# Wide and narrow slab products of a two-block transformer, reordered in runs over two k-tiles

## The edit

The loop over k-tiles of a chunk goes in steps of two. The wide products of both k-tiles come first, then their narrow products: four wide, then four narrow. A chunk of three k-tiles makes one run of two k-tiles and one of a single k-tile. The wait for a single k-tile of the activations (`ready`, in a few slabs) stands ahead of that k-tile's wide products as before. `start` and `stop` fall on the same products.

```diff
--- before.py
+++ after.py
@@ -584,24 +584,28 @@
 
 
             pe.wait_ge(lo_ready, G + 1)
-            for k in range(kt):
-                if ready is not None:
-                    pe.wait_ge(h_ready, ready + k + 1)
-                start, stop = first and k == 0, last and k == kt - 1
-                for b in range(2):
-                    if tok:
-                        pe.matmul(ps[:, s, b, :], acts[:, k0 + k, 0, b * P:(b + 1) * P],
-                                  split[:, slot, k, :, :].rearrange("p h n -> p (h n)"), start=start, stop=False)
-                    else:
-                        pe.matmul(ps[:, s, b, :], split[:, slot, k, 0, b * P:(b + 1) * P],
-                                  acts[:, k0 + k, :, :].rearrange("p h t -> p (h t)"), start=start, stop=False)
-                for b in range(2):
-                    if tok:
-                        mm = pe.matmul(ps[:, s, b, 0:SLAB], acts[:, k0 + k, 1, b * P:(b + 1) * P],
-                                       split[:, slot, k, 0, :], start=False, stop=stop)
-                    else:
-                        mm = pe.matmul(ps[:, s, b, 0:T], split[:, slot, k, 1, b * P:(b + 1) * P],
-                                       acts[:, k0 + k, 0, :], start=False, stop=stop)
+            for k2 in range(0, kt, 2):
+                ks = range(k2, min(k2 + 2, kt))
+                for k in ks:
+                    if ready is not None:
+                        pe.wait_ge(h_ready, ready + k + 1)
+                    for b in range(2):
+                        if tok:
+                            pe.matmul(ps[:, s, b, :], acts[:, k0 + k, 0, b * P:(b + 1) * P],
+                                      split[:, slot, k, :, :].rearrange("p h n -> p (h n)"),
+                                      start=first and k == 0, stop=False)
+                        else:
+                            pe.matmul(ps[:, s, b, :], split[:, slot, k, 0, b * P:(b + 1) * P],
+                                      acts[:, k0 + k, :, :].rearrange("p h t -> p (h t)"),
+                                      start=first and k == 0, stop=False)
+                for k in ks:
+                    for b in range(2):
+                        if tok:
+                            mm = pe.matmul(ps[:, s, b, 0:SLAB], acts[:, k0 + k, 1, b * P:(b + 1) * P],
+                                           split[:, slot, k, 0, :], start=False, stop=last and k == kt - 1)
+                        else:
+                            mm = pe.matmul(ps[:, s, b, 0:T], split[:, slot, k, 1, b * P:(b + 1) * P],
+                                           acts[:, k0 + k, 0, :], start=False, stop=last and k == kt - 1)
             mm.then_inc(chunk_used, 1)
 
         offset = [HALF_SLABS]
```

## The computation

```python
mod = silu(c) @ w_ada + b_ada
proj = modulate(rmsnorm(x, g_norm_mix), sh1, sc1) @ w_in          # 2048 x 3072
...
x = x + gt1 * (concat([y_lru, y_pool]) @ w_out)                   # 2048 x 2048
f = (silu(h @ w_ffn_gate) * (h @ w_ffn_up)) @ w_ffn_down          # width 5632
x = x + gt2 * f
...
proj = rmsnorm_2(x, attn_norm_w) @ w_in_2                         # 2048 x 11264
merged = sigmoid(g_ret) * (o_ret @ w_ret_up) + sigmoid(g_moba) * (o_moba @ w_moba_up)
x = x + merged @ w_out_2
x = x + (silu(a) * b) @ w_ffn_down_2                              # a, b: convolved halves of h2 @ w_ffn_up_2
return rmsnorm_2(x, final_norm_w)
```

## Baseline

| what | value |
|---|---|
| time before, median of 3 | 2561.42 us (2560.34 to 2562.47) |
| profiled execution, its own time | 2559.11 us |
| its span in the profile | 2556.9 us |
| TensorE matmul busy | 2505.9 us (98%), 14500 products |
| TensorE weight load busy | 2143.5 us (84%), 14500 loads |
| VectorE busy | 1824.1 us (71%) |
| ScalarE busy | 1185.4 us (46%) |
| mean granted TensorE clock | 0.991 |

### Its profile

One profiled execution on the slowest core, in us unless ns is written; L12 is line 12 of the kernel. 1 busy time (PEld: TensorE's weight loads), 2 busy tenths in 40 slices (PEclk: granted clock), 3 DMA queues, 4 the chain that ended last, 5 costly groups with the idle time before them and its releaser, 6 DMA issues.

```text
span 2556.9 us, 39644 instructions
## 1 busy us (share of the span) xinstructions
PE 2505.9 (98%) x14500; PEld 2143.5 (84%) x14500; DVE 1824.1 (71%) x2346; ACT 1185.4 (46%) x1454; POOL 17.5 (1%) x52
## 2 busy tenths in 40 slices
PE   5999999999999999999999999999999999999998
PEld 1677888888888888888888888888888888888887
DVE  3478988997556655688685665676788668875886
ACT  2355444544444444554444554445544444444443
POOL 0000000000000000000000000000000000000000
PEclk7999999999999999999999999999999999999999
DMA  9988978787555565565555555665555655555554
GB/s 390 397 337 335 374 263 306 244 300 273 189 187 187 191 205 177 169 208 195 186 167 173 165 173 189 189 183 196 182 183 187 196 175 187 197 193 184 184 169 125
DMA packets 159037, 556.63 MB, mean 218 GB/s; under 512 B 16576, under 2 KB 22720, under 8 KB 158928
## 3 DMA queue, kind: packets, MB, share of 16 engines
q1 hardware_dynamic: 157600, 551.94, 63.4%
q0 software_dynamic: 1328, 3.21, 0.5%
HBM read 552.47 MB, written 2.10 MB: 217 GB/s over the span
## 4 chain that ended last, share of the span: by engine, by line
PE 87%; DVE 7%; DMA 3%; ACT 2%; issue 2%; SPq 0%; DVEq 0%; ACTq 0%
PE ps L596 53%; PE ps L603 26%; DMA ride<-in_w_ada 3%; PE ps L593 2%; DVE split L1301 2%; PE ps L600 1%; PE pm L624 1%; DVE acc_ada L1361 1%; ACT split L948 1%; PE pm L643 0%; DVE x_t L1467 0%; DVE val L1314 0%; DVE low L1311 0%; DVE val L1312 0%; DVE h_s L1670 0%
## 5 line engine op out<-in xcount | busy, mean ns | idle before, releaser
L1301 DVE TENSOR_TENSOR split<-raw,split 128x1024 fp32r<-128x1024 f32 (+1 forms) x864 | 1031.0, 1204 | 620.0 <-ACT split L948 615.1
L948 ACT ACTIVATE split<-raw 128x1024 fp32r<-128x1024 f32 (+1 forms) x864 | 896.7, 1043 | 1109.2 <-PE ps L603 1025.1
L596 PE MATMUL ps<-h_s,split 128*128 128x512 f32 x3880 | 1228.4, 398 | 6.6 <-DVE h_s L1445 3.2
L603 PEld LDWEIGHTS ps<-h_s,split 128*128 128x128 f32 x3880 | 730.4, 188 | 172.9
L603 PE MATMUL ps<-h_s,split 128*128 128x256 f32 x3880 | 763.8, 278 | 0.0
L596 PE MATMUL ps<-mid_s,split 128*128 128x512 f32 x2336 | 734.9, 396 | 0.5 <-DVE split L1301 0.4
L596 PEld LDWEIGHTS ps<-h_s,split 128*128 128x128 f32 x3880 | 593.7, 189 | 19.5 <-issue 12.1
L603 PEld LDWEIGHTS ps<-mid_s,split 128*128 128x128 f32 x2336 | 438.9, 188 | 103.7
L603 PE MATMUL ps<-mid_s,split 128*128 128x256 f32 x2336 | 459.0, 278 | 0.0
L596 PEld LDWEIGHTS ps<-mid_s,split 128*128 128x128 f32 x2336 | 355.7, 189 | 2.0 <-DVE split L1301 0.9
L955 ACT ACTIVATE low<-ps 128x512 f32<-128x512 f32 x246 | 142.4, 579 | 0.0
(11 more groups left out here) (273 smaller groups left out, 1247.7 us busy)
## 6 DMA issues: line engine op xcount, KB each, us to landing
raw<-in_w_in SPq DMA_DIRECT2D x224, 512.0 KB, 3.5
raw<-in_w_ffn_down SPq DMA_DIRECT2D x128, 512.0 KB, 4.3
ride<-in_w_ada SPq DMA_DIRECT2D x44, 1024.0 KB, 10.5
raw<-in_w_ffn_gate SPq DMA_DIRECT2D x88, 512.0 KB, 3.4
raw<-in_w_ffn_up SPq DMA_DIRECT2D x88, 512.0 KB, 3.8
raw<-in_w_ffn_a SPq DMA_DIRECT2D x88, 512.0 KB, 4.2
raw<-in_w_ffn_b SPq DMA_DIRECT2D x88, 512.0 KB, 4.3
raw<-in_w_out SPq DMA_DIRECT2D x64, 512.0 KB, 4.4
```

The lines of the kernel that those rows point to most:

```text
L596: pe.matmul(ps[:, s, b, :], split[:, slot, k, 0, b * P:(b + 1) * P], acts[:, k0 + k, :, :].rearrange("p h t -> p (h t)"), start=start, sto ...
L603: mm = pe.matmul(ps[:, s, b, 0:T], split[:, slot, k, 1, b * P:(b + 1) * P], acts[:, k0 + k, 0, :], start=False, stop=stop)
L948: act.activation(split[:, c, 0:kt, 0, :], raw[:, CHUNKS * s + c, 0:kt, :], ACT.Copy).then_inc(hi_ready, 1)
L1301: dve.tensor_tensor(split[:, c, 0:kt, 1, :], raw[:, CHUNKS * s + c, 0:kt, :], split[:, c, 0:kt, 0, :].bitcast(F32), ALU.subtract).then_inc ...
```

## Measured

About level: a run takes 0.48% more time than it did.

The kernel after takes 2572.93 us (median of 6, 2571.51 to 2574.9) against 2560.18 us for the kernel before beside it: 12.75 us more, a ratio of 1.0048 with a 95% interval of 1.0038 to 1.0058. It is slower, where no change was forecast; the time lies just inside the stated range (2547 to 2573 us). The span of the profiled execution went from 2556.9 to 2570.7 us, 13.8 us.

What follows compares the result with a forecast made beforehand. The prediction took TensorE to bound the kernel in every stage, through the pace of slab products; costs by product and column summed to zero change, so 2560 us, with 2547 to 2573 us holding 8 times in 10.

Steps and rivals of the forecast that it cites:

- TensorE bounds the kernel: Whole kernel: chain of waits puts 53% of the span on wide slab products, 26% on narrow; gaps a few microseconds.
- In every stage: Whole kernel: TensorE was claimed to be the bound in all stages, with no stage excepted.
- nothing is added or removed: Slab products: same products, weight loads and columns issued, so only the pace at which products follow one another can matter.
- the price by product: Slab products: narrow 0.120 us, wide 0.229, whatever the neighbour; two of each make 0.697, no cost by change of width.
- a sum of zero for the change: Runs of eight slab products: cost by product and column only, so no change, 2560 us; chance of same 0.50.
- The way to slower: Runs of four narrow products: 0.009 us more per eight, 1600 runs, 15 us, about 2576 us; chance of slower 0.22.
- 0.230 us for a narrow pair: Narrow pair in a k-tile: 0.697 - 0.46, about 0.230 us, split into steps of 0.120 and 0.110.
- The way to faster: Changes of width in a run: each may hold some ns, halved; 6 ns a run give 2551 us; chance of faster 0.28.

## Afterwards

### Why the prediction was wrong

The main cause of the outcome: with the same products and the same waits, eight slab products took 1.403 us in the order of four wide and four narrow, and 1.394 us in pairs. Over about 1600 such runs, 8.7 ns each, that is the 13.8 us by which the span grew, and TensorE's busy time grew by 13.5 of them. The loss is in the narrow products: four take 0.48 us in a row and 0.46 in two pairs. What the runs show behind it is that the products settle into a repeating rhythm, whose pace goes with the whole repeated order and not with its parts; why the order of four has the slower pace was not found.

| order of eight products (W 512 columns, N 256) | us for eight | time, us |
|---|---|---|
| W W N N, twice (before) | 1.394 | 2560.18 to 2561.26 |
| W N, four times | 1.388 or 1.412 | 2569.01 |
| W W W N N W N N | 1.400 | 2568.89 |
| W W W W N N N N (after) | 1.403 | 2572.93 |
| W W N W W N N N | 1.413 | 2585.91 |

- That TensorE bounds the kernel at the place of the change was right. The gaps before the slab products stayed at a few microseconds, and the busy time of VectorE, ScalarE and GpSimd moved by less than 2 us. "In every stage" was too wide: in the first 125 us of the kernel before, TensorE was busy for 94.5 us, and its longest waits there were for a DMA.
- That nothing is added or removed, so that only the pace of the slab products could change the time, was right.
- The step that failed is the price by product: a narrow product at 0.120 us, taken from the closing slab, where narrow follows narrow throughout, a wide one at 0.229, "whatever its neighbour", hence a sum of zero for the change. The runs show 8.7 ns more for each run of eight. The price from one loop and the k-tile of another were solved as if they belonged to one order. Counting settles it: W W N N twice, W W W N N W N N and W W N W W N N N have the same products and the same number of every kind of step by width, and take 2561, 2569 and 2586 us; the last two also agree in how often each kind of step stays on one PSUM bank.
- The way to slower that the prediction named (a step from narrow to narrow at 0.120 us, one into a wide product at 0.110, 2576 us) came within about 3 us of the time, and the narrow products of a run of four did take 0.48 in place of 0.46 us. That it came so close is luck. Its 0.230 us for a narrow pair is said to be 0.697 - 0.46, which is 0.237. In the kernel before, between 600 and 2480 us, the step from narrow to narrow is 0.115 us on average and the one into a wide product 0.116; in the kernel after both are 0.118. And by it the two mixed orders, with as many steps of each kind as the kernel before, would have cost nothing. The way to faster (each change of width costs some ns and the change halves their number, 2551 us) falls with the result, which has half the changes and is 12.75 us slower. The alternating order has twice the changes of the kernel before and one sequence throughout, and it ran at 1.412 us for eight products ahead of an interruption and at 1.388 behind it.
- In the stage of three k-tiles a chunk, where a run of four wide and four narrow alternates with one of two and two, the kernel after needs 2.086 us for three k-tiles and the kernel before 2.090. The run of four has no fixed cost of its own.

What part the loads have is shown in one order only. In the kernel before and in the kernel after, nearly every load of a slab product starts 2 to 5 ns after the product ahead of it has started. Loads of 128 columns that follow one another start 0.112 us apart (the one-column products), and the 256 columns of a narrow product take 0.107 us at the granted clock of 1.00 (2.4 GHz), so the two lie side by side. With 128 columns in the narrow products, in the order of four, the loads do set the pace: three of four narrow steps took 0.113 us, the first 0.06, and the kernel got only 41 us faster (a single execution), where the columns alone would have given 357. With 256 columns it stays open. With narrow products that load 64 columns of weights in place of 128 and write half as many outputs, the order in pairs went from 2561.12 to 2579.85 us and the order of four from 2572.93 to 2551.97; yet nearly all steps behind a narrow product lie between 0.112 and 0.125 us with the short loads as with the whole ones, so the shortest step did not fall with the load. With narrow products of 320 columns the two orders differ by 2.2 us.

The Trainium skill, TensorE: Matmul & The Clock Gate, section "Back-to-back issue gap", says that in a stream of loads and products the spacing is set by both, pipelined. That leaves room for an order to change the pace. These runs show that it does, by 12.75 us with whole loads and by 28 us the other way with half loads, but not which of the two sets it. The same page of the Trainium skill, section "LDWEIGHTS (loading the stationary operand)", gives a load its columns divided by 1.2 in nanoseconds, an estimate of 107 ns for 128 columns; the trace of the one-column products has 0.112 us between the starts of loads, 5% more.

What stays open: what sets the pace of each order with 256 columns, whether the loads or something else that repeats with the order, and why the alternating order has two paces.

### What to carry to other kernels

When products of two widths, each with a load of its own, follow one another without gaps, a reordering that is neutral by count can still move the time by half a per cent or more, either way (here by 12.75 us, by 2.2 with narrow products of 320 columns and by 28 the other way with half loads), and a price per product taken from another loop of the kernel doesn't forecast it. Read the pace as starts over whole repetitions, in every stage, and time the orders against each other; a longer run of equal products is not better by itself. An order that has been chosen for one product width or load length has to be chosen again when either changes: with half loads the slower order became the faster one.

### What was not expected of the hardware

- The alternating order has two steady paces on the same instructions, 1.388 and 1.412 us for eight products; the change came at 16 one-column products between slab products.
- Halving the narrow products' loads, and their outputs with them, made the order in pairs slower, by 18.7 us.
- Three narrow products in a row (with one alone) cost 25 us, four in a row 12.75 us.
- With narrow products of 128 columns the loads set the pace, 0.11 us apart, and the first wide step behind such a run took 0.286 us in place of 0.233.
